# Forget-logit value pass first, compression and forget rows placed between value tiles, in an eight-core decoder layer

### What is the reference?

```python
def compress_blocks(kv, pe, w1, w2):          # blocks of 32 tokens, stride 16
    ...
    blocks = blocks + pe[None, None, :, None, :]
    ...
    return jax.nn.gelu(flat @ w1) @ w2

def forgetting_attention(q, k, v, log_f):
    cf = lax.cumsum(log_f, axis=1).transpose(0, 2, 1)
    ...
    s = s + (cq[..., :, None] - cf[..., None, :])
    p = masked_softmax(s, kpos[None, :] <= t[:, None])
    ...

def hybrid_mixer(h, positions, w_in, b_forget, pe_ck, w1_ck, w2_ck, pe_cv, w1_cv, w2_cv,
                 w_up_nsa, w_up_fox, w_o):
    (q_n, k_c, v_c, k_s, v_s, k_w, v_w, gate_n, q_f, k_f, v_f, f_logit,
     gm_nsa, gm_fox) = jnp.split(h @ w_in, split_points, axis=-1)
    o_nsa = nsa_attention(...)    # compressed, selected and window attention, gated
    log_f = jax.nn.log_sigmoid((f_logit + b_forget).astype(jnp.float32))
    o_fox = forgetting_attention(heads(q_f, N_HEADS_FOX), heads(k_f, N_HEADS_FOX),
                                 heads(v_f, N_HEADS_FOX), log_f)
    merged = jax.nn.sigmoid(gm_nsa) * (o_nsa @ w_up_nsa) + jax.nn.sigmoid(gm_fox) * (o_fox @ w_up_fox)
    return merged @ w_o
```

### Which lines change?

- The two value passes change places: the columns with the forget logits come first, the 392 columns second.
- In the second pass, TensorE makes the hidden products of the compression after tiles 1 and 3, turns the forget logits after tile 4 and makes the compressed keys and values after tile 5. ScalarE's and VectorE's parts of this move with them. The two compressions now share one block buffer, and the second's weights are loaded after its token pairs.
- The weight ring gets a place that is used once, and four blocks are loaded ahead instead of three.
- VectorE makes the low parts of weight block 5 ahead of the rotary operations instead of behind them.
- The second score unit runs before own chunk 5, and that chunk is cut in two around the third. The sigmoid of its result moves to the end of the score units.

```diff
@@ -188,16 +188,17 @@
-RING_AT = (0, 2, 4, 8, 10, 20, 43, 32, 45, 28, 16)
+RING_AT = (0, 2, 4, 8, 10, 20, 43, 32, 45, 12, 16, 40)
 RING = 6
-EARLY = 3
-HIGH_AT = (6, 12, 13, 14, 15, 22, 23)
-RING_LATE = RING_AT.index(20)
+EARLY = 4
+HIGH_AT = (6, 28, 29, 14, 15, 22, 23)
+HIGH_EARLY = 3
 OWN_CHUNKS = 6
...
 FFN_AT = OUT_AT + 4
-FREED = {OUT_AT + 2: 6, OUT_AT + 3: 7, FFN_AT + 4: 8, FFN_AT + 5: 9, FFN_AT + 10: 10}
+ONCE = 11
+FREED = {EARLY - 1: ONCE, OUT_AT + 2: 6, OUT_AT + 3: 7, FFN_AT + 4: 8, FFN_AT + 5: 9, FFN_AT + 10: 10}
 FFN_FULL = FF // HALF
 FFN_REST = FF - FFN_FULL * HALF
 FFN_CHUNKS = FFN_FULL + 1
...
@@ -421,18 +424,18 @@
         high = [r_tile(a) for a in HIGH_AT]
         h_own = [by_features(a) for a in (19, 7)]
         gates_hi, gates_lo = (r_tile(18)[:, c:c + 24 * NT].rearrange("p (k c) -> p k c", k=NT) for c in (HALF, HALF + 24 * NT))
-        w1 = [f_tile(20 + 2 * kv, 2).rearrange("p (j m) -> p j m", j=16) for kv in range(2)]
+        w1 = [f_tile(28 + 2 * kv, 2).rearrange("p (j m) -> p j m", j=16) for kv in range(2)]
         pairs = [f_tile(40 + g) for g in range(2)]
         rope_own = [f_tile(18)[:, c:c + P] for c in (2 * P, 3 * P)]
-        blk_t = [f_tile(a, 2) for a in (26, 24)]
-        blk = [t.rearrange("p (j g c) -> p j g c", j=16, g=2) for t in blk_t]
-        blk_m = [t.rearrange("p (j m) -> p j m", j=16) for t in blk_t]
+        blk_t = f_tile(32, 2)
+        blk = blk_t.rearrange("p (j g c) -> p j g c", j=16, g=2)
+        blk_m = blk_t.rearrange("p (j m) -> p j m", j=16)
         hid = [sb(f"hid{kv}", [P, P]) for kv in range(2)]
         kc_t = sb("kc_t", [P, P])
         vc_t = sb("vc_t", [P, P])
-        ps_hid, ps_kc, ps_vc = [ps[:, 3 + kv, 0:P] for kv in range(2)], ps[:, 5, 2 * P:3 * P], ps[:, 2, 3 * P:3 * P + HD]
+        ps_hid, ps_kc, ps_vc = [ps[:, 3 + kv, 0:P] for kv in range(2)], ps[:, 5, 2 * P:3 * P], ps[:, 1, 3 * P:3 * P + HD]
         gate_s = sb("gate_s", [P, 24])
-        sg = [f_tile(28 + b) for b in range(2)]
+        sg = [f_tile(12 + b) for b in range(2)]
         q_tok, q_fox_tok = f_tile(33)[:, HALF:T], f_tile(32)
         q_t = f_tile(33)[:, 0:HALF].rearrange("p (n t) -> p n t", n=HEADS // 2)
@@ -441,8 +444,10 @@
         stack_source = [kf_t[n // 2] if kind == "fox" else (ks_t if kind == "slc" else kw_t)[:, FIRST_TILE[kind] * P:] for kind, n in STACKS]
         stack_cols = [BLOCKS[kind] * P for kind, _ in STACKS]
         lf = [sb(f"lf{i}", [P, HD]) for i in range(6)]
-        frow, cum, rest = (f_tile(a)[0:HEADS] for a in (24, 25, 26))
-        mid_part = f_tile(27).bitcast(BF16)[0:HEADS, 0:T]
+        ps_flat = ps[:].rearrange("p a b -> p (a b)")
+        frow, cum, rest = (f_tile(a)[0:HEADS] for a in (30, 31, 32))
+        mid_part = f_tile(33).bitcast(BF16)[0:HEADS, 0:T]
+        ps_forget = ps_flat[0:HEADS, 6 * HALF:6 * HALF + T]
         masks = f_tile(42).bitcast(BF16)
         slc_mask, win_mask, cmp_mask, ident_b = masks[:, 0:T], masks[:, T:T + 5 * P], masks[:, T + 5 * P:T + 6 * P], masks[:, T + 6 * P:T + 7 * P]
         fox_rows = f_tile(44).bitcast(BF16)
...
@@ -742,6 +746,8 @@
                     sp.wait_ge(p_["merge"], 6)
                 elif place == 10:
                     sp.wait_ge(p_["tail_used"], OUT_AT + 4)
+                elif place == ONCE:
+                    sp.wait_ge(p_["blocks"], 10)
                 sp.dma_start(ring[place], aps["w_tail"][i]).then_inc(tail_in[place], 16)
@@ -756,23 +762,21 @@
             sp.wait_ge(p_["own_moved"], 4)
             token_pairs(0)
-            sp.wait_ge(p_["v_fox_mm"], NT)
-            for kv in range(2):
-                sp.dma_start(w1[kv], aps["w1"][kv]).then_inc(p_["w1_in"], 16)
+            sp.wait_ge(p_["v_mm"], NT)
+            sp.dma_start(w1[0], aps["w1"][0]).then_inc(p_["w1_in"], 16)
             sp.wait_ge(p_["blocks"], 5)
...
             token_pairs(1)
-
-            sp.wait_ge(p_["v_mm"], NT // 2)
+            sp.dma_start(w1[1], aps["w1"][1]).then_inc(p_["w1_second"], 16)
+
+            sp.wait_ge(p_["v_first_mm"], NT // 2)
             for i in range(EARLY):
                 tail_weights(i)
-            sp.wait_ge(p_["v_mm"], NT)
+            sp.wait_ge(p_["v_first_mm"], NT)
             sp.wait_ge(p_["own_moved"], 6)
             for i in range(EARLY, 2 * OWN_CHUNKS):
-                if i == RING_LATE:
-                    sp.wait_ge(p_["hid_mm"], 2)
                 tail_weights(i)
             for i in range(2 * OWN_CHUNKS, TAIL_N):
                 if i == OUT_AT + 4:
@@ -1112,34 +1116,58 @@
                 for half in parts:
                     n = 2 * i + half
                     if half == parts[0]:
-                        act.wait_ge(tail_in[PLACE[i]], 16 * (PLACE_TURN[i] + (PLACE[i] >= RING)))
+                        act.wait_ge(tail_in[PLACE[i]], 16 * (PLACE_TURN[i] + (RING <= PLACE[i] < ONCE)))
                     if n >= len(high):
...
                     act.copy(high[n % len(high)], ring_raw[PLACE[i]][half]).then_inc(p_["w_high"], 1)
-            for t in range(NT):
-                act.wait_ge(p_["v_fox_mm"], t + 1)
+            def value_copied(t):
+                act.wait_ge(p_["v_first_mm"], t + 1)
                 act.copy(v_t[t][:, 0:V_FIRST], ps[:, v_bank[t % 2][0], 0:V_FIRST]).then_inc(p_["v_copied"], 1)
-            act.copy(gates_hi[:], w_gates[:]).then_inc(p_["g_hi"], 1)
-
-            act.wait_ge(p_["v_mm"], NT // 2)
-            weight_high(0, (0,))
-
-            act.wait_ge(p_["v_mm"], NT)
-            act.wait_ge(p_["own_moved"], 6)
-            weight_high(0, (1,))
-            weight_high(1)
-            weight_high(2, (0,))
-
+
+            def hidden_of(kv):
+                act.wait_ge(p_["hid_mm"], kv + 1)
+                act.activation(hid[kv][:], ps_hid[kv], ACT.Gelu_apprx_tanh).then_inc(p_["hid"], 1)
             exp_table()
...
             act.activation(lf[2][:], lf[1][:], ACT.Exp).then_inc(p_["fl_exp"], 1)
-            for kv in range(2):
-                act.wait_ge(p_["hid_mm"], kv + 1)
-                act.activation(hid[kv][:], ps_hid[kv], ACT.Gelu_apprx_tanh).then_inc(p_["hid"], 1)
-
-            weight_high(2, (1,))
+            value_copied(0)
+            value_copied(1)
+            hidden_of(0)
+            value_copied(2)
+            value_copied(3)
+            hidden_of(1)
+            weight_high(0, (0,))
+            value_copied(4)
+            act.wait_ge(p_["f_mm"], 1)
+            act.copy(frow, ps_forget).then_inc(p_["cf"], 1)
+            weight_high(0, (1,))
+            act.wait_ge(p_["cf"], 2)
+            act.wait_ge(p_["mask"], 11)
+            act.copy(forget[0:HEADS], cum).then_inc(p_["cf"], 1)
+            value_copied(5)
+            act.wait_ge(p_["cmp_mm"], 1)
+            act.wait_ge(p_["zeroed"], 2)
+            for rows in (slice(0, HD), slice(HD, P)):
+                act.copy(kc_t[rows, rows], ps_kc[rows, rows]).then_inc(p_["cmp_out"], 1)
+            act.wait_ge(p_["cmp_mm"], 2)
+            for rows in (slice(0, HD), slice(HD, P)):
+                act.copy(vc_t[rows, rows], ps_vc[rows, :]).then_inc(p_["cmp_out"], 1)
+            act.wait_ge(p_["cf"], 4)
+            act.copy(mid_part, rest).then_inc(p_["cf"], 1)
+            weight_high(1, (0,))
+            value_copied(6)
+            act.wait_ge(p_["cf"], 5)
+            act.copy(forget[32:32 + HEADS], mid_part).then_inc(p_["fox_rows"], 1)
+            act.wait_ge(p_["cf"], 6)
+            act.copy(forget[64:64 + HEADS], rest).then_inc(p_["fox_rows"], 1)
+            act.copy(gates_hi[:], w_gates[:]).then_inc(p_["g_hi"], 1)
+            act.wait_ge(p_["v_first_mm"], NT)
+            act.wait_ge(p_["own_moved"], 6)
+            weight_high(1, (1,))
+            value_copied(7)
+            weight_high(2)
             weight_high(3)
             def own_taken(c):
@@ -1152,23 +1180,23 @@
                     twice = bank.rearrange("p (h d) -> p h d", h=HEADS).unsqueeze(2).to_broadcast([P, HEADS, 2, HD])
                     act.activation(q_fox_tok.rearrange("p (h s d) -> p h s d", h=HEADS, s=2), twice, ACT.Copy, scale=-SCALE).then_inc(p_["own_taken"], 1)
+                elif c < OWN_CHUNKS - 1:
+                    act.activation(sg[c // 2 - 1][:, halves(c % 2)], bank, ACT.Sigmoid).then_inc(p_["own_taken"], 1)
                 else:
-                    act.activation(sg[c // 2 - 1][:, halves(c % 2)], bank, ACT.Sigmoid).then_inc(p_["own_taken"], 1)
+                    act.copy(sg[1][:, halves(1)], bank).then_inc(p_["own_taken"], 1)
             own_taken(0)
...
             own_taken(1)
+            weight_high(6)
             act.wait_ge(p_["gates_mm"], 1)
             act.activation(gate_s[:], ps[:, 0, 0:24], ACT.Sigmoid).then_inc(p_["own_taken"], 1)
-            weight_high(6)
             weight_high(7)
...
                 act.copy(q_fox[0][:, 4 * n:4 * n + 4, :], ps[:, (2, 5)[n]].rearrange("p (n t) -> p n t", n=4)).then_inc(p_["q_copied"], 1)
-            act.wait_ge(p_["f_mm"], 1)
```

(176 more changed lines are left out.)

### What did one profiled run look like?

One profiled execution on the slowest core, in us unless ns is written; L12 is line 12 of the kernel. 1 busy time (PEld: TensorE's weight loads), 2 busy tenths in 40 slices (PEclk: granted clock), 3 DMA queues, 4 the chain that ended last, 5 costly groups with the idle time before them and its releaser, 6 DMA issues.

```text
span 1141.2 us, 13822 instructions; the slowest of 8 cores (1116.7 to 1141.2 us)
## 1 busy us (share of the span) xinstructions
PE 1099.6 (96%) x5187; PEld 916.5 (80%) x5187; DVE 776.8 (68%) x1048; ACT 495.9 (43%) x751; POOL 278.4 (24%) x211
## 2 busy tenths in 40 slices
PE   6799999999999999999999999999999899999997
PEld 5687888888888888887788887888997668877786
DVE  4798846556676766468988695640147896578896
ACT  4454323223233323233335544431116866657774
POOL 0100344444545454300000113463000044400000
PEclk8999888888999999999999999999999999999999
DMA  8820646656767673597655762132068710089980
GB/s 262 266 74 20 202 157 196 197 170 192 229 187 235 205 229 115 162 289 214 190 150 170 236 193 63 47 112 51 30 206 282 257 38 1 30 259 338 344 302 19
DMA packets 64306, 197.37 MB, mean 173 GB/s; under 512 B 6640, under 2 KB 7920, under 8 KB 57200
## 3 DMA queue, kind: packets, MB, share of 16 engines
q1 hardware_dynamic: 64240, 196.49, 55.3%
HBM read 173.14 MB, written 21.23 MB: 170 GB/s over the span
## 4 chain that ended last, share of the span: by engine, by line
PE 77%; DVE 12%; DMA 5%; ACT 3%; issue 2%; SPq 1%; DVEq 0%; ACTq 0%
PE ps L2289 11%; PE ps L2290 11%; PE ps L2291 11%; PE ps L2394 4%; PE ps L2396 4%; PE ps L2395 4%; PE ps L2482 4%; PE ps L2484 3%; PE ps L2483 3%; DMA f_main<-act_d 3%; PE ps L2625 3%; PE ps L2246 2%; PE ps L2520 2%; PE ps L2248 2%; PE ps L2247 2%; PE ps L2453 2%
## 5 line engine op out<-in xcount | busy, mean ns | idle before, releaser
L2289 PE MATMUL ps<-r_main,r_z 128*128 128x512 f32 x616 | 249.9, 406 | 8.5 <-DVE r_main L1514 7.2
L2291 PE MATMUL ps<-r_main,r_z 128*128 128x512 f32 x616 | 249.1, 404 | 0.0
L2290 PE MATMUL ps<-r_main,r_z 128*128 128x512 f32 x616 | 249.0, 404 | 0.0
L1346 POOL TENSOR_TENSOR r_z<-f_main,r_z 128x512 fp32r<-128x512 f32 x103 | 146.3, 1421 | 244.8 <-ACT r_z L838 244.8
L838 ACT CAST r_z<-f_main 128x512 fp32r<-128x512 f32 x127 | 77.7, 619 | 186.9 <-PE ps L2291 142.1
L2289 PEld LDWEIGHTS ps<-r_main,r_z 128*128 128x128 f32 x616 | 122.1, 198 | 35.9 <-DVE r_main L1514 9.0
L2291 PEld LDWEIGHTS ps<-r_main,r_z 128*128 128x128 f32 x616 | 122.1, 198 | 25.3
L2290 PEld LDWEIGHTS ps<-r_main,r_z 128*128 128x128 f32 x616 | 122.2, 198 | 24.8
L1958 DVE TENSOR_TENSOR tile_float32r<-tile_float,tile_float32r 128x1024 fp32r<-128x1024 f32 x106 | 124.7, 1226 | 7.5 <-ACT tile_float32r L1118 7.1
L2394 PE MATMUL ps<-r_main 128*128 128x512 f32 x308 | 120.6, 392 | 3.0 <-DVE r_main L1760 1.8
L2396 PE MATMUL ps<-r_main 128*128 128x512 f32 x308 | 119.9, 389 | 0.0
(11 more groups left out here) (286 smaller groups left out, 1932.9 us busy)
## 6 DMA issues: line engine op xcount, KB each, us to landing
tile_float<-in_w_tail SPq DMA_DIRECT2D x53, 1024.0 KB, 8.2
f_main<-in_ada SPq DMA_DIRECT2D x56, 512.0 KB, 7.3
act_d<-f_main SPq DMA_DIRECT2D x77, 256.0 KB, 2.3
f_main<-act_d SPq DMA_DIRECT2D x35, 512.0 KB, 5.6
f_main<-in_wg SPq DMA_DIRECT2D x10, 1024.0 KB, 6.5
f_main<-in_wu SPq DMA_DIRECT2D x10, 1024.0 KB, 6.3
f_w<-in_wo SPq DMA_DIRECT2D x20, 512.0 KB, 4.1
f_r<-in_ada SPq DMA_DIRECT2D x16, 512.0 KB, 15.2
```

Of the source, the lines that this page charges most:

```text
L1346: pool.tensor_tensor(prod_lo_t[slot], source_of(g), prod_hi_t[slot].bitcast(F32), ALU.subtract).then_inc(s["wl"], 1)
L2289: pe.matmul(out, wh, hi, start=start, stop=False, skip_group_check=True)
L2290: pe.matmul(out, wh, lo, start=False, stop=False, skip_group_check=True)
L2291: return pe.matmul(out, wl, hi, start=False, stop=stop, skip_group_check=True)
```

### What were the times without the change?

| | us |
|---|---|
| median of 2 timed runs | 1128.98 (1123.39 and 1134.57) |
| profiled execution, its time | 1142.96 |
| span of its slowest core, core 6 | 1141.2, granted clock 0.964 |
| span of its shortest core, core 3 | 1116.7, granted clock 0.992 |
| TensorE busy, core 6 | 1099.6 (96%) |
| VectorE busy, core 6 | 776.8 (68%) |
| ScalarE busy, core 6 | 495.9 (43%) |
| chain that ended last, core 6 | PE 77%, DVE 12%, DMA 5%, ACT 3% |

### Did it help?

The edit saved 1.4% of the run time.

| | before | changed |
|---|---|---|
| all timed runs, median us | 1134.94 (10 runs) | 1127.96 (11 runs) |
| ratio, changed to before | | 0.9864, 95% interval 0.9799 to 0.993 |
| runs in which no core was disturbed, median us | 1121.8 (5 runs) | 1112.5 (5 runs) |
| undisturbed cores, median span us | 1117.7 (102 spans) | 1108.5 (80 spans) |
| profiled run, span of core 3 | 1116.7 | 1106.8 |

The kernel became faster, by 1.4% in the ratio. In many runs of either kernel one pair of cores or more has a lower clock for a long stretch (0.82 from 105 to 265 us on core 6 in the profiled run) and ends 15 us or more late, so what follows goes by the undisturbed cores, those with a mean granted clock of at least 0.985: they gained 9.2 us, 0.8%.

A forecast was written before the change was run, and what follows sets the result against it. TensorE was taken to bound the kernel almost everywhere, leaving its idle time and clock: 6.2 us of waits plus perhaps 1 us of clock, less 1 to 2 us of new waiting, about 6 us gained; 1121 us, between 1111 and 1130.

The forecast's parts named there:

- three waits for VectorE: Own chunks and first score units, core 3: TensorE's waits of 2.33, 1.07 and 2.83 us would go, 6.2 us.
- new waits between the value tiles: Second hidden product needs the first, forget chain, four block sums and late weights: 1 to 2 us lost there or at first own blocks.
- load lead: At the first own blocks: the loaded lead would be about the same as before.
- both mechanisms: Block 5's low parts ahead of rotary operations remove 2.33 us; scoring the second unit ahead of own chunk 5 removes 2.83 us.
- the 1.07 us wait: From VectorE's full queue, the scan alone 2.27 us; should go as scan and forget work move into the value passes.
- The clock term: Stretch from 880 us: clock 0.81 loses 1.9 us; without TensorE's earlier gaps perhaps 1 us comes back.
- the wait for block 5: Own chunks: 2.33 us for low parts VectorE makes behind the rotary operations; put ahead of them, it goes.
- The feared slower end: Late token pairs and second compression weights stall TensorE 5 us or more, clock falls 20 us, sigmoid delays merge: about 1134 us.

### Why was the prediction right in its direction and range, and where its steps missed?

The prediction said that nothing but TensorE's idle time and clock could be won, that three waits for VectorE (6.2 us) would go, that about 1 us of clock would come back, and that 1 to 2 us would be lost to new waits between the value tiles: 6 us in all. Undisturbed cores gained 9.2 us, from 1117.7 to 1108.5 us; the ratio over the runs is 0.9864, interval 0.9799 to 0.993. The median of all timed runs was 1127.96 us and that of the undisturbed ones 1112.5 us, and the stated range of 1111 to 1130 us holds both; it was wide against the gain, as the forecast said. The single figure of 1121 us does not follow from the sum either: 6 us off 1128.98 us gives 1123 us.

**The main cause.** VectorE reaches its first scaling (of the first score unit's exponentials), on which TensorE's first transposes hang, 10.2 us earlier: 38.7 us behind TensorE's first own-chunk matmul instead of 48.9 us. The two engines no longer wait for each other in queue order in the own chunks and the first score units. On core 3 the way from the first own-chunk matmul to the first head's value product fell from 60.9 to 50.7 us, on every core to 50.7 or 50.8 us; everything behind it takes as long as before. Three parts make it: the move of compression and forget rows (with the swapped passes and the load lead) is worth 4.3 us by itself and takes 1.4 us back in the value passes; on top of it, low parts of weight block 5 ahead of the rotary operations are worth 2.6 us, and score units ahead of own chunk 5 with its halves between them 3.3 us. These two were undone each alone and both together, and the figures agree to 0.1 us. They do not add up with the move: without it both orders are worth 3.6 us and not 5.9, and the second score unit waits 2.61 us for the forget rows. Undoing the first alone brought back a wait of 2.36 us; undoing the second alone a wait of 1.75 us ahead of the first transposes, because VectorE's second row maximum stands in its queue ahead of the first scaling and waits for TensorE. The forecast called both mechanisms as they are. What it had wrong is how their worth is counted, in waits of TensorE and its clock. The Trainium skill, "TensorE: Matmul & The Clock Gate", section "Architectural detail: the array is 16× 32×32, not 1× 128×128", says that VectorE's and ScalarE's queues are strictly first in, first out; the traces agree: undoing the unit order left VectorE's first scaling behind a maximum that waited for TensorE.

**The waits were worth more than they read.** The three waits forecast as gone show 6.2 us of idle, with a fourth of 0.33 us 6.6 us, and they did go. The way to the first transposes became 8.9 us shorter. About 1.1 us of that is work that only moved (eight transposes and two products). The rest, some 1.2 us, is at least in half the way a wait is shown: the matmul before the 1.07 us wait started at 876.99 us and the one behind it at 878.44, 1.45 us apart where 0.23 us is usual, so this wait cost 1.22 us, and the four together cost 7.2 us by their starts. The idle time is counted from a matmul's shown end, 0.39 us after its start. The Trainium skill, "Perfetto Trace Analysis", section "Tensor Engine Instruction (MATMUL, LD_WEIGHTS)", says that the ends of matmuls are estimated and not observed. The trace alone cannot show that; it shows starts 0.23 us apart with durations of 0.39 us, so that idle time read from ends comes out short.

**A term was missing.** From the first transposes to the first head's value product the kernel took 11.25 us before and takes 9.98 us now, although two waits of about 1 us stand there. With the units back behind own chunk 5 it was 11.3 us at full clock. The reason is that VectorE sets the pace from its first scaling on: the value product starts 12.04 to 12.05 us behind the scaling both before (seven of eight cores) and now (all eight), with TensorE's clock at half for a part of it or not. Before, TensorE's transposes followed the scaling by 0.75 us, as soon as they could; now TensorE comes to them 2.03 us behind it. VectorE is 1.3 us ahead, and that 1.3 us is the part of the gain that no wait of TensorE showed. The forecast counted only the visible waits.

**The clock term had the wrong price.** The forecast read the granted clock of 0.81 from 880 us as 1.9 us lost, of which 1 us would return. The fall behind it is shorter than the 20 us that the forecast also names: on core 3 the clock is 1.00 up to 885 us, 0.62 and 0.69 in the next two stretches of 5 us, and 1.00 again from 895 us, which is 3.5 us of clock lost. Filling the waits with useless matmuls kept the clock at 1.00 on six of eight cores, and on these six the way from the first transposes to the first value product took 11.25 to 11.34 us, as on seven cores before with the clock at half: VectorE was busy 4.86 of 5 us there and set the pace. On the eighth core before it took 1.1 us more, of which the value products behind it gave 0.9 us back. The fall did cost elsewhere. On three of the eight cores the clock had fallen already behind the wait for block 5, and those took 51.2 us instead of 49.65 to the first transposes. In the changed kernel no core shows either fall, so a clock term exists, but it is 1.6 us on three cores and nothing on the others. That the clock falls with idle time and comes back with work is also what the Trainium skill, "TensorE: Matmul & The Clock Gate", section "What's actually happening", states. The filled kernel agrees. But with both orders undone TensorE had the same waits around the first transposes as with the unit order alone undone, and the clock fell there on none of eight cores in the one and on seven in the other; what makes that difference is open.

**The cost in the value passes was not waiting.** The forecast set 1 to 2 us against the gain for waits between the value tiles. The passes became 1.4 us longer, but about 1.1 us of it is the moved transposes and products, and no wait is shown in them. The sum came out near for another reason, and the moved work cancels against the own chunks.

**The load lead is not indifferent.** The forecast called it about the same. With three blocks ahead instead of four, four of eight cores took 53.5 to 53.9 us for the way that takes 50.7, behind ScalarE waits for weights of up to 3.4 us; the median core took 1110.7 us. The hidden products used to stand ahead of the own chunks and gave the loads 7 us; now they stand earlier, and the fourth block makes up for it. That it is this and not another effect of the ring was not tried.

The feared slower end did not come about: the second compression's products came without a shown wait of TensorE, and the late sigmoid cost nothing that can be seen, with 81.3 us of value products and 137.1 us behind them in both kernels.

### What carries over to other kernels?

Before adding up waits, follow the queue of the engine that ends them: an instruction that waits for TensorE, placed ahead of one that TensorE waits for, hands its wait on (with both orders undone, VectorE's wait of 3.68 us for the second unit's scores came back as one of 1.75 us of TensorE). Find the first instruction behind which that engine sets the pace, and ask how much earlier it comes: here that gave 10.2 us, the visible waits 6.6 us. An order that starts work earlier is worth more when its inputs are moved earlier too: on TensorE's path the two orders without the move gave 3.6 us, and the move by itself 2.9 us, but together 8.8 us. A lowered TensorE clock had a price here only where TensorE set the pace; look at the busiest other engine in the same stretch.

### What did the runs show of the hardware?

The granted clock fell behind single waits of 2.33 us on three of eight cores and not on the other five, in the same program before the change. With block 5 put back behind the rotary operations it again fell on three (partly others), and they were 1.5 to 1.7 us behind the rest. The cores did not load alike either: with three blocks ahead the first late weight block kept ScalarE waiting 3.21 us on core 0 and 1.48 us on core 2.
